# Paired attention: the second head's transposed probabilities are copied out of PSUM by VectorE, the first head's by ScalarE

## The chip, the cores and the metric

The kernel runs on one core of a Trainium2 chip. Its engines are TensorE (PE, with PEld for the loading of weights), VectorE (DVE), ScalarE (ACT), GpSimd (POOL) and SyncE (SP), which issues DMAs. Each engine works through its own list of instructions in order; they meet by semaphores. The metric is the time of one execution on the device in microseconds; below stands the median of several runs.

## The reference, cut to what matters

Three transformer blocks follow one another on one sequence of 512 tokens, width 1024. The change touches three attentions of the second and third block:

```
# block 2, each of 8 heads (2 key-value groups), three branches, added with gates:
s = q @ k^T;  s = s + mask;  p = softmax(s) * gate;  o += p @ v
#   compressed branch: 31 keys;  selected and window branch: keys up to the query (causal)
# block 3, neighbourhood attention, 8 heads of 64:  p = softmax(q k^T + bias), o = p v
# block 3, latent attention, 8 heads, q and k of 96, v of 64:
s = jnp.einsum('bqhd,bkhd->bhqk', q_blk, k).astype(jnp.float32) * scale
p = jax.nn.softmax(s, axis=-1)
return jnp.einsum('bhqk,bkhd->bqhd', p.astype(v.dtype), v)
```

Everything is float32. The kernel computes two heads side by side (a pair), and each branch ends in p @ v, for which p has to stand with the keys on the partitions.

## The kernel before, in words

`phase_attention_pairs` is called three times: for the sparse attention of block 2 ("nsa", which this document calls the sparse stage), for the neighbourhood attention ("na") and for the latent attention ("mla"). Each call has 4 pairs of heads. Its work is a list of items. An item is one branch of one pair for one tile of 128 queries: 16 items in the neighbourhood and the latent stage, all 512 keys wide. In the sparse stage a pair has 9 items: the compressed branch for all four query tiles at once (a "whole" item, 31 keys), and then for each query tile the selected and the window branch with 128, 256, 384 and 512 keys; 36 items in all.

What happens to item x, and where it stands in the code:

- TensorE, `scores` (L2369; L2363 for a whole item): the products q k^T of both heads, into PSUM banks 0 and 1 or 2 and 3, by turns.
- VectorE, `before` (L2448 and L2450; L2436 to L2441 for a whole item): adds the bias where there is one, in PSUM, and reduces to the negated maximum.
- ScalarE, `exponential` (L2523; L2518): exponential from PSUM to SBUF, one instruction for each head, with the row sums.
- VectorE, `after` (L2471 to L2481; L2462 to L2467): the reciprocal of the sums, the gate where there is one, and the scaling of the probabilities by it, one instruction for each head.
- TensorE, `turn` (L2385; L2380): transposes the probabilities in blocks of 128x128, the first head into PSUM bank 4, the second into bank 5.
- ScalarE, `copy` (L2538; L2534): copies both banks to SBUF by one instruction.
- TensorE, `product` (L2406, L2401): multiplies by v and adds in bank 6 (or 6 and 7).
- VectorE, `evacuate` (L2488, L2490): once for each pair, the output from PSUM to SBUF.

The order on each engine is written out by hand. On TensorE it is, for each x: `turn(x)`, `scores(x + 2)`, `product(x - 1)`. On VectorE: `after(x + 1)`, `before(x + 2)`, at some x `evacuate`. On ScalarE: `copy(x)`, `exponential(x + 2)`. Banks 4 and 5 have only one copy each, so `turn(x)` waits until the transposes of x - 1 are copied:

```
pe.wait_ge(s("att_prob").sem, s("att_prob").at(x + 1))
if x >= 1:
    pe.wait_ge(s("att_copied").sem, s("att_copied").at(x))
```

In the sparse and the neighbourhood stage the `fill` (class `FillTiles`) adds products of a later weight matrix on TensorE between these steps (L249 to L251, in PSUM bank 7). In the neighbourhood stage each item but the last has two such pieces, in the sparse stage one piece stands behind 16 of the 36 items. Its other parts are on ScalarE (`take`, L3089 and L3090 or L3266, and the split of a weight tile, L208), on VectorE (`gate`, L3094, L3098, in the sparse stage alone) and on GpSimd (L219). The latent stage has no fill.

Of the kernel before, what the change touches and what calls it, by code (L numbers as in the profile page):

```python
# [8 lines left out]
ACT = mybir.ActivationFunctionType  # L9
# [3 lines left out]
P = 128  # L13
T = 512
# [2246 lines left out]
def phase_attention_pairs(K, label, pairs, p_unit, pt_unit, load=None, fill=None, x_back=False, whole_units=None):  # L2261
# [19 lines left out]
    def is_whole(x):  # L2281
        return items[x][1] is None
# [50 lines left out]
    def cols(at, x):  # L2333
        return K.small[:, at + 2 * (x % 4):at + 2 * (x % 4) + 2]

    with nc.Block() as block:
        @block.sync
# [16 lines left out]
        def _(pe):  # L2354
# [17 lines left out]
            def turn(x):  # L2372
                pe.wait_ge(s("att_prob").sem, s("att_prob").at(x + 1))
                if x >= 1:
                    pe.wait_ge(s("att_copied").sem, s("att_copied").at(x))
                if is_whole(x):
                    p = rows_of_eight(prob(x)[:, 0, :wide(x)], x)
# [11 lines left out]
            def product(x):  # L2389
                c, i, b = items[x]  # L2390
                if is_whole(x):
                    return
                pe.wait_ge(s("att_copied").sem, s("att_copied").at(x + 1))
                if c >= OUTS and first_of(x):
                    pe.wait_ge(s("att_out").sem, s("att_out").at(c - OUTS + 1))
# [34 lines left out]
        def _(dve):  # L2430
# [65 lines left out]
            before(1)  # L2496
            after(0)
            for x in range(n):
                if x + 1 < n:
                    after(x + 1)  # L2500
                if x + 2 < n:
                    before(x + 2)
                c = items[x][0] - 1
                if c >= 0 and x == ends[c] + OUTS:
                    evacuate(c)
                if fill:
                    fill.gate(dve, x)
# [3 lines left out]
        def _(act):  # L2511
# [16 lines left out]
            def copy(x):  # L2528
                act.wait_ge(s("att_turned").sem, s("att_turned").at(x + 1))
                if x >= 2 and products(x - 2):  # L2530
                    act.wait_ge(s("att_pv").sem, s("att_pv").at(products(x - 2)))
                if is_whole(x):
                    w = br(x)["width"](0)
                    nc.scalar.activation(turned(x)[:w], K.ps[:w, 4:6, :], ACT.Copy).then_inc(s("att_copied").sem, s("att_copied").n())  # L2534
                    return
                bl = blocks(x)
                w = bl[-1][1]
                nc.scalar.activation(turned(x)[:w, :, :P * len(bl)], K.ps[:w, 4:6, :P * len(bl)],  # L2538
                                     ACT.Copy).then_inc(s("att_copied").sem, s("att_copied").n())
            exponential(0)  # L2540
# [967 lines left out]
```

## Time and profile before

| | |
|---|---|
| median of 3 runs | 2966.19 us (2963.69 to 2966.8) |
| profiled execution, its own time | 2958.57 us |
| span in its trace | 2956.8 us |
| TensorE busy | 2800.1 us, 95% |
| VectorE busy | 1032.5 us, 35% |
| ScalarE busy | 971.9 us, 33% |
| mean granted clock of TensorE | 0.97 |
| sparse stage | about 1909 to 2067 us |
| neighbourhood stage | about 2207 to 2350 us |
| latent stage | about 2402 to 2472 us |

The span goes from the first to the last instruction. A busy share is a mean over stages with different limits: that an engine is busy for a third of the span does not say that it has idle time in the stage that is asked about. The granted clock is 1.00 at the full level of TensorE (2.4 GHz) and 0.50 at the lower one (1.2 GHz); a value between is a mixture over the stretch. Durations are those of single instructions; two that follow on one engine overlap a little, so what an instruction costs in a full queue is the distance of the starts.

### The profile page before, as it was taken

How to read it: one execution, taken by the hardware profiler on the slowest of the kernel's cores; microseconds unless marked ns; L12 is line 12 of the kernel's file. 1: busy time of each engine (PE TensorE's matmuls, PEld its weight loads, DVE VectorE, ACT ScalarE, POOL GpSimd, SP SyncE). 2: the span in 40 equal slices, each digit the busy share in tenths (PEclk: the TensorE clock that was granted, in tenths of full speed). 3: DMA queues.
4: the chain of work that ended last, by engine and by line, in shares of the span. 5: the costliest groups of instructions: out<-in, count | busy, mean ns of one | idle time of the engine just before them, and what ended most of it. 6: DMA issues, size and time to landing. Idle time of an engine off the chain costs nothing. (4 is left out here: it accounts for less than half of the span.)

```text
span 2956.8 us, 38020 instructions
## 1 busy us (share of the span) xinstructions
PE 2800.1 (95%) x15612; PEld 2198.0 (74%) x15612; DVE 1032.5 (35%) x1680; ACT 971.9 (33%) x1386; POOL 1162.8 (39%) x394
## 2 busy tenths in 40 slices
PE   8999999999989998999999899798999989999998
PEld 7887878788768787678878687366787637688876
DVE  2110123989343560331110401566303345511103
ACT  3221232233553424342211421255224445422212
POOL 4444453455442256164434541111332211544443
PEclk9999999999999999999999999899999989999999
DMA  4222232234300323122222223200331101222221
GB/s 161 99 99 86 100 114 71 92 118 146 118 27 31 143 100 129 43 82 90 98 100 87 98 98 147 81 29 22 143 114 57 68 29 58 71 101 98 100 95 62
DMA packets 42129, 266.49 MB, mean 90 GB/s; under 512 B 4240, under 2 KB 5648, under 8 KB 14096
## 3 DMA queue, kind: packets, MB, share of 16 engines
q1 hardware_dynamic: 38400, 256.28, 24.0%
q10 hardware_dynamic: 3600, 8.39, 0.7%
q8 instruction: 94, 1.54, 0.2%
q14 instruction: 35, 0.29, 0.0%
HBM read 247.87 MB, written 16.78 MB: 90 GB/s over the span
## 5 line engine op out<-in xcount | busy, mean ns | idle before, releaser
L219 POOL TENSOR_TENSOR weights_lo<-weights_raw,weights_hi 128x2048 fp32r<-128x2048 f32 x193 | 899.7, 4662 | 1460.6 <-ACT weights_hi L208 1460.6
L249 PE MATMUL psum<-x_hi,weights_hi 128*128 128x512 f32 x2274 | 901.2, 396 | 8.1 <-POOL weights_lo L219 3.1
L250 PE MATMUL psum<-x_lo,weights_hi 128*128 128x512 f32 x2274 | 891.0, 392 | 0.0
L251 PE MATMUL psum<-x_hi,weights_lo 128*128 128x512 f32 x2274 | 890.3, 392 | 0.0
L208 ACT ACTIVATE weights_hi<-weights_raw 128x2048 fp32r<-128x2048 f32 x193 | 369.6, 1915 | 766.9 <-PE psum L251 729.1
L249 PEld LDWEIGHTS psum<-x_hi,weights_hi 128*128 128x128 f32 x2274 | 431.0, 190 | 120.4 <-issue 26.0
L251 PEld LDWEIGHTS psum<-x_hi,weights_lo 128*128 128x128 f32 x2274 | 430.6, 189 | 91.3
L250 PEld LDWEIGHTS psum<-x_lo,weights_hi 128*128 128x128 f32 x2274 | 431.4, 190 | 88.6 <-issue 0.7
L472 DVE SCALAR_TENSOR_TENSOR arena<-arena,psum 128x512 f32<-128x512 f32 x66 | 45.4, 688 | 565.6 <-PE psum L251 558.6
L249 PE MATMUL psum<-h_hi,weights_hi 128*128 (+1 forms) x528 | 208.4, 395 | 7.3 <-PEq L429 7.3
L250 PE MATMUL psum<-h_lo,weights_hi 128*128 (+1 forms) x528 | 206.7, 391 | 0.0
L251 PE MATMUL psum<-h_hi,weights_lo 128*128 (+1 forms) x528 | 206.5, 391 | 0.0
L1140 DVE SCALAR_TENSOR_TENSOR psum<-arena,vecs,psum 128x511 f32<-128x511 f32 (+17 forms) x240 | 159.5, 734 | 11.7 <-ACT arena L1097 9.0
L546 DVE SCALAR_TENSOR_TENSOR arena<-arena,psum 128x512 f32<-128x512 f32 x24 | 16.5, 688 | 323.3 <-PE psum L251 323.3
L249 PEld LDWEIGHTS psum<-h_hi,weights_hi 128*128 128x128 f32 x528 | 99.8, 189 | 30.0 <-issue 9.2
L250 PEld LDWEIGHTS psum<-h_lo,weights_hi 128*128 128x128 f32 x528 | 100.0, 189 | 21.3 <-issue 0.7
L251 PEld LDWEIGHTS psum<-h_hi,weights_lo 128*128 128x128 f32 x528 | 99.9, 189 | 21.0
L461 ACT ACTIVATE arena<-psum 128x512 f32<-128x512 f32 x66 | 39.5, 598 | 230.0 <-PE psum L251 224.7
L2523 ACT ACTIVATE arena<-psum,small 128x512 f32<-128x512 f32 (+3 forms) x96 | 55.0, 580 | 127.9 <-DVE small L2450 127.9
L2448 DVE TENSOR_TENSOR psum<-psum,arena 128x256 f32<-128x256 f32 (+1 forms) x48 | 33.4, 696 | 151.4 <-PE psum L2369 151.3
L2369 PE MATMUL psum<-arena 64*128 64x512 f32 (+4 forms) x256 | 80.6, 589 | 3.7 <-PEq L2672 2.7
L249 PE MATMUL psum<-rounded,weights_hi 128*128 128x512 f32 x190 | 76.6, 403 | 5.8 <-DVE rounded L408 3.5
(396 smaller groups left out, 3320.7 us busy)
## 6 DMA issues: line engine op xcount, KB each, us to landing
weights_raw<-in_stream SPq DMA_DIRECT2D x201, 1024.0 KB, 4.8
keep_gates<-arena ACTq DMA_DIRECT2D x24, 256.0 KB, 2.0
arena<-keep_gates SPq DMA_DIRECT2D x3, 2048.0 KB, 9.0
arena<-keep_x SPq DMA_DIRECT2D x3, 2048.0 KB, 8.7
keep_x<-arena SPq DMA_DIRECT2D x2, 2048.0 KB, 9.2
arena<-in_w_k SPq DMA_DIRECT2D x2, 2048.0 KB, 9.0
arena<-in_na_bias SPq DMA_DIRECT2D x1, 3584.0 KB, 11.4
keep_x<-arena ACTq DMA_DIRECT2D x1, 2048.0 KB, 6.7
```

What stands on the lines that cost most here:

```text
L208: K.nc.scalar.activation(K.whi[:, slot, :, :], K.raw[:, slot, :, :], ACT.Copy).then_inc(K.s("hi_ready").sem, 1)
L219: K.nc.gpsimd.tensor_tensor(K.wlo[:, 1 - slot, :, :], K.raw[:, 1 - slot, :, :], K.whi[:, 1 - slot, :, :].bitcast(F32), ALU.subtract).then_ ...
L249: K.nc.tensor.matmul(out, whi, xhi, start=start, stop=False)
L250: K.nc.tensor.matmul(out, whi, xlo, start=False, stop=False)
L251: return K.nc.tensor.matmul(out, wlo, xhi, start=False, stop=stop)
L461: nc.scalar.activation(sg[:, slot, :], K.ps[:, 2 * slot, :], ACT.Silu).then_inc(silu.sem, silu.n(1, times))
L472: nc.vector.scalar_tensor_tensor(h[:, slot, :], sg[:, slot, :], weight, K.ps[:, 2 * slot + 1, :], ALU.mult, ALU.mult).then_inc(h_ready.sem ...
L546: nc.vector.scalar_tensor_tensor(K.A[:, m, :], K.A[:, m, :], ALPHA, K.ps[:, m, :], ALU.mult, ALU.add).then_inc(s("sum_taken").sem, s("sum_ ...
L1140: ins = nc.vector.scalar_tensor_tensor(acc[:, back:], K.A[:, 8 + c, :T - back], w, acc[:, back:], ALU.mult, ALU.add)
L2369: last = nc.tensor.matmul(K.ps[:, scores_bank(x) + side, :w], q, k[:, :w], start=True, stop=True)
L2448: nc.vector.tensor_tensor(out, out, bias, ALU.add).then_inc(s("att_bias").sem, s("att_bias").n())
L2523: last = nc.scalar.activation(prob(x)[:, side, :w], K.ps[:, b + side, :w], ACT.Exp, bias=cols(PMAX, x)[:, side:side + 1], accum_out=cols(P ...
```

## The change

The helper `copied(x)` gives the partitions and the columns of item x that are to be copied, and `copy_wait` the waits that the copy had. ScalarE's copy now takes the first head alone (bank 4). VectorE has a new `copy_other(x)`, which takes the second head (bank 5) and signals by a semaphore of its own, `att_copied_1`. In VectorE's loop it stands behind `after(x + 1)` and ahead of `before(x + 2)`. TensorE waits for both semaphores before `turn` and before `product`. The lines behind the new helpers move by 8 to 10 (for example L2450 becomes L2460, L2481 becomes L2491; the new copy is L2511).

```diff
--- before.py
+++ after.py
@@ -2333,6 +2333,14 @@
     def cols(at, x):
         return K.small[:, at + 2 * (x % 4):at + 2 * (x % 4) + 2]
 
+    def copied(x):
+        return (br(x)["width"](0), T) if is_whole(x) else (blocks(x)[-1][1], P * len(blocks(x)))
+
+    def copy_wait(eng, x):
+        eng.wait_ge(s("att_turned").sem, s("att_turned").at(x + 1))
+        if x >= 2 and products(x - 2):
+            eng.wait_ge(s("att_pv").sem, s("att_pv").at(products(x - 2)))
+
     with nc.Block() as block:
         @block.sync
         def _(sp):
@@ -2373,6 +2381,7 @@
                 pe.wait_ge(s("att_prob").sem, s("att_prob").at(x + 1))
                 if x >= 1:
                     pe.wait_ge(s("att_copied").sem, s("att_copied").at(x))
+                    pe.wait_ge(s("att_copied_1").sem, s("att_copied_1").at(x))
                 if is_whole(x):
                     p = rows_of_eight(prob(x)[:, 0, :wide(x)], x)
                     for i in range(NT):
@@ -2391,6 +2400,7 @@
                 if is_whole(x):
                     return
                 pe.wait_ge(s("att_copied").sem, s("att_copied").at(x + 1))
+                pe.wait_ge(s("att_copied_1").sem, s("att_copied_1").at(x + 1))
                 if c >= OUTS and first_of(x):
                     pe.wait_ge(s("att_out").sem, s("att_out").at(c - OUTS + 1))
                 opens = b == min(range(len(pairs[c]["branches"])), key=lambda u: (bool(pairs[c]["branches"][u].get("whole")), u))
@@ -2495,9 +2505,15 @@
             before(0)
             before(1)
             after(0)
+            def copy_other(x):
+                copy_wait(dve, x)
+                w, n_cols = copied(x)
+                nc.vector.tensor_copy(turned(x)[:w, 1, :n_cols], K.ps[:w, 5, :n_cols]).then_inc(
+                    s("att_copied_1").sem, s("att_copied_1").n())
             for x in range(n):
                 if x + 1 < n:
                     after(x + 1)
+                copy_other(x)
                 if x + 2 < n:
                     before(x + 2)
                 c = items[x][0] - 1
@@ -2526,17 +2542,10 @@
                 last.then_inc(s("att_exp").sem, s("att_exp").n())
 
             def copy(x):
-                act.wait_ge(s("att_turned").sem, s("att_turned").at(x + 1))
-                if x >= 2 and products(x - 2):
-                    act.wait_ge(s("att_pv").sem, s("att_pv").at(products(x - 2)))
-                if is_whole(x):
-                    w = br(x)["width"](0)
-                    nc.scalar.activation(turned(x)[:w], K.ps[:w, 4:6, :], ACT.Copy).then_inc(s("att_copied").sem, s("att_copied").n())
-                    return
-                bl = blocks(x)
-                w = bl[-1][1]
-                nc.scalar.activation(turned(x)[:w, :, :P * len(bl)], K.ps[:w, 4:6, :P * len(bl)],
-                                     ACT.Copy).then_inc(s("att_copied").sem, s("att_copied").n())
+                copy_wait(act, x)
+                w, n_cols = copied(x)
+                nc.scalar.activation(turned(x)[:w, 0, :n_cols], K.ps[:w, 4, :n_cols], ACT.Copy).then_inc(
+                    s("att_copied").sem, s("att_copied").n())
             exponential(0)
             exponential(1)
             if fill:
```

How VectorE's list changes in the latent stage, from the scalings of item 1 on (the tile pair_scratch holds probabilities and their transposes). Before:

```order
L2471 RECIPROCAL small<-small 128x2 [waits att_exp]
L2481 TENSOR_SCALAR pair_scratch<-pair_scratch,small 128x512 [waits att_dve]
L2481 TENSOR_SCALAR pair_scratch<-pair_scratch,small 128x512
L2450 TENSOR_REDUCE small<-psum 128x2 [waits att_scores]
L2471 RECIPROCAL small<-small 128x2 [waits att_exp]
L2481 TENSOR_SCALAR pair_scratch<-pair_scratch,small 128x512 [waits att_dve]
L2481 TENSOR_SCALAR pair_scratch<-pair_scratch,small 128x512
L2450 TENSOR_REDUCE small<-psum 128x2 [waits att_scores]
```

Now, from the same place:

```order
L2481 RECIPROCAL small<-small 128x2 [waits att_exp]
L2491 TENSOR_SCALAR pair_scratch<-pair_scratch,small 128x512 [waits att_dve]
L2491 TENSOR_SCALAR pair_scratch<-pair_scratch,small 128x512
L2511 COPY pair_scratch<-psum 128x512 [waits att_turned]
L2460 TENSOR_REDUCE small<-psum 128x2 [waits att_scores]
L2481 RECIPROCAL small<-small 128x2 [waits att_exp]
L2491 TENSOR_SCALAR pair_scratch<-pair_scratch,small 128x512 [waits att_dve]
L2491 TENSOR_SCALAR pair_scratch<-pair_scratch,small 128x512
L2511 COPY pair_scratch<-psum 128x512 [waits att_turned]
L2460 TENSOR_REDUCE small<-psum 128x2 [waits att_scores]
```

A COPY of 128x512 stands between the two scalings of one item and the reduction of the next, once for each item.

VectorE's list in the sparse stage where one pair ends and the next begins with its whole item (arena holds probabilities and transposes, L2436 or L2446 is the first instruction of the whole item). Before:

```order
L2481 TENSOR_SCALAR arena<-arena,small 128x512 [waits att_dve]
L2481 TENSOR_SCALAR arena<-arena,small 128x512
L2436 TENSOR_TENSOR psum<-psum,arena 128x2x124 [waits att_scores]
L2438 TENSOR_REDUCE small<-psum 128x8 [waits att_bias]
L2441 TENSOR_TENSOR psum<-psum,small 128x2x124 [waits att_bias]
L2462 TENSOR_REDUCE small<-arena 128x8 [waits att_exp]
L2463 TENSOR_TENSOR arena<-arena 128x248 [waits att_dve]
L2464 RECIPROCAL small<-small 128x8 [waits att_dve]
L2466 TENSOR_TENSOR small<-small 128x8 [waits att_dve]
L2467 TENSOR_TENSOR arena<-arena,small 128x248 [waits att_dve]
L2448 TENSOR_TENSOR psum<-psum,arena 128x2x128 [waits att_scores]
L2450 TENSOR_REDUCE small<-psum 128x2 [waits att_bias]
```

Now:

```order
L2491 TENSOR_SCALAR arena<-arena,small 128x512 [waits att_dve]
L2491 TENSOR_SCALAR arena<-arena,small 128x512
L2511 COPY arena<-psum 128x512 [waits att_pv,att_turned]
L2446 TENSOR_TENSOR psum<-psum,arena 128x2x124 [waits att_scores]
L2448 TENSOR_REDUCE small<-psum 128x8 [waits att_bias]
L2451 TENSOR_TENSOR psum<-psum,small 128x2x124 [waits att_bias]
L2472 TENSOR_REDUCE small<-arena 128x8 [waits att_exp]
L2473 TENSOR_TENSOR arena<-arena 128x248 [waits att_dve]
L2474 RECIPROCAL small<-small 128x8 [waits att_dve]
L2476 TENSOR_TENSOR small<-small 128x8 [waits att_dve]
L2477 TENSOR_TENSOR arena<-arena,small 128x248 [waits att_dve]
L2511 COPY arena<-psum 128x512 [waits att_pv,att_turned]
```

One copy stands ahead of the whole item's bias addition and one behind its last scaling, ahead of the addition of the item after it.

## Rows read from the trace of the kernel before

**Rows 1.** The page: busy time of each engine, us (share) xinstructions.
```profile
PE 2800.1 (95%) x15612; PEld 2198.0 (74%) x15612; DVE 1032.5 (35%) x1680; ACT 971.9 (33%) x1386; POOL 1162.8 (39%) x394
```

**Rows 2.** Stretches: us; busy of PE, PEld, DVE, ACT, POOL (xcount); clock; DMA; GB/s.
```profile
1908.00:2067.00 159.00, 140.50 (x960) 97.70 (x960) 102.64 (x241) 77.92 (x190) 18.05 (x4) 0.89 0.11 42
1965.00:1977.00 12.00, 9.50 (x44) 6.23 (x43) 8.34 (x15) 5.75 (x13) 4.51 (x1) 0.72 0.23 88
2198.00:2350.00 152.00, 149.55 (x870) 108.53 (x868) 58.15 (x84) 63.74 (x107) 41.36 (x9) 1.00 0.18 67
...
2420.00:2471.90 51.90, 49.87 (x396) 31.88 (x394) 30.14 (x56) 31.74 (x66) 0.00 (x0) 1.00 0.00 1
1112.00:1120.00 8.00, 5.47 (x46) 5.27 (x45) 0.00 (x0) 6.06 (x9) 5.82 (x2) 1.00 0.33 122
```

**Rows 3.** Waits, 1908 to 2067: us in total, times, longest.
```profile
PE psum L2385 <- ACT arena L2538: 12.4, 8, 2.5
```

**Rows 4.** Latent stage in time: start, length, engine, line, [idle before].
```profile
2454.04 0.69 ACT L2523 ACTIVATE pair_scratch<-psum,small 128x512 f32<-128x512 f32 x1 [1.37 <-DVE small L2450]
...
2455.38 1.02 ACT L2538 ACTIVATE pair_scratch<-psum 128x1024 f32<-128x1024 f32 x1
2455.52 0.17 DVE L2471 RECIPROCAL small<-small 128x2 f32<-128x2 f32 x1 [1.51 <-ACT pair_scratch L2523]
2455.72 0.88 DVE L2481 TENSOR_SCALAR pair_scratch<-pair_scratch,small 128x512 f32<-128x512 f32 x2
...
2456.52 1.22 DVE L2450 TENSOR_REDUCE small<-psum 128x2 f32<-128x1024 f32 x1
...
2457.00 1.09 PE L2385 MATMUL psum<-mats,pair_scratch 128*128 128x128 f32 x8
2457.77 0.69 ACT L2523 ACTIVATE pair_scratch<-psum,small 128x512 f32<-128x512 f32 x1 [1.37 <-DVE small L2450]
...
2460.77 1.09 PE L2385 MATMUL psum<-mats,pair_scratch 128*128 128x128 f32 x8
```

**Rows 5.** Neighbourhood stage in time: a copy from PSUM and what follows it.
```profile
2329.94 0.69 DVE L2490 COPY arena<-psum 128x512 f32<-128x512 f32 x1 [1.49 <-PE psum L2406]
2330.55 0.15 DVE L2471 RECIPROCAL small<-small 128x2 f32<-128x2 f32 x1
```

**Rows 6.** VectorE by shape, 1908 to 2067: busy us, mean ns, idle before.
```profile
L2450 DVE TENSOR_REDUCE small<-psum 128x2 f32<-128x512 f32 x8 | 5.5, 692 | 0.3
...
L2450 DVE TENSOR_REDUCE small<-psum 128x2 f32<-128x256 f32 x8 | 3.4, 425 | 0.3
```

**Rows 7.** Latent stage in time: the start, and the last copy.
```profile
2415.46 1.23 DVE L2450 TENSOR_REDUCE small<-psum 128x2 f32<-128x1024 f32 x1 [2.98 <-PE psum L2369]
...
2468.99 1.02 ACT L2538 ACTIVATE pair_scratch<-psum 128x1024 f32<-128x1024 f32 x1 [1.39 <-PE psum L2385]
```

**Rows 8.** Neighbourhood stage in time: the bias addition.
```profile
2334.79 1.23 DVE L2448 TENSOR_TENSOR psum<-psum,arena 128x1024 f32<-128x1024 f32 x1 [3.17 <-PE psum L2369]
```

**Rows 9.** Sparse stage in time: second to third pair, and the first pair's place.
```profile
1940.20 0.43 DVE L2448 TENSOR_TENSOR psum<-psum,arena 128x256 f32<-128x256 f32 x1
...
1977.88 0.43 DVE L2448 TENSOR_TENSOR psum<-psum,arena 128x256 f32<-128x256 f32 x1 [1.52 <-PE psum L2369]
...
1986.30 1.04 ACT L2538 ACTIVATE arena<-psum 128x1024 f32<-128x1024 f32 x1
...
1987.48 1.07 PE L2385 MATMUL psum<-mats,arena 128*128 128x128 f32 x8 [0.35 <-ACT arena L2538]
...
1989.79 0.42 DVE L2467 TENSOR_TENSOR arena<-arena,small 128x248 f32<-128x248 f32 x1
...
1990.29 1.06 PE L2380 MATMUL psum<-mats,arena 128*31 128x128 f32 x8
```

**Rows 10.** Sparse stage in time: the wait behind the weight split.
```profile
1965.19 1.92 ACT L208 ACTIVATE weights_hi<-weights_raw 128x2048 fp32r<-128x2048 f32 x1
...
1967.75 1.08 PE L2385 MATMUL psum<-mats,arena 128*128 128x128 f32 x4 [2.50 <-ACT arena L2538]
```

## The prediction

> **What bounds the kernel now.** TensorE is busy for 95% of the span [rows 1], so the first question is whether the three stages that run the paired attention are bound by it too. The view by stretches answers it [rows 2]. The sparse pairs (1908 to 2067) have TensorE busy 140.5 of 159 us, VectorE 102.6 and ScalarE 77.9, and the granted clock is 0.89. The neighbourhood pairs (2198 to 2350) have TensorE busy 149.6 of 152 us and VectorE only 58.2. The latent pairs, from 2420 to 2471.9, have TensorE busy 49.9 of 51.9 us, VectorE and ScalarE 30 and 32. So I read the waits next. In the sparse stage TensorE waits 12.4 us in 8 times for ScalarE's copy [rows 3]: the copy does stand on the path there at some places.
>
> Last, the order in time, which shows what busy shares hide. One item of the latent stage reads [rows 4]: exponential on ScalarE at 2454.04; VectorE's reciprocal at 2455.52, when the exponential's sums are there; two scalings at 2455.72; the reduction of the next item at 2456.52; the next exponential at 2457.77, which had idled 1.37 us for that reduction. The steps are 1.48 + 0.20 + 0.80 + 1.25 = 3.73 us and they close a circle: VectorE to ScalarE and back. TensorE's own circle is as long, 3.77 us (2457.00 to 2460.77). So this stage has two bounds of the same length, and ScalarE's copy (2455.38 to 2456.40) lies in ScalarE's idle time before the exponential. It is free where it is. On VectorE nothing in the circle is idle except the wait for the exponential itself.
>
> **The change, part by part.** ScalarE's 68 copies of both heads (36 + 16 + 16 items) become copies of one head; 68 copies of the other head are added to VectorE. TensorE gets a second semaphore to wait for before each set of transposes and each product.
>
> *Price of one VectorE copy.* The kernel before has the same operation in the evacuation: 128x512 from PSUM, 0.69 us long; the reciprocal queued behind it starts 0.61 us after it [rows 5]. So a 512-wide copy holds VectorE for 0.61 us. For narrower ones the reductions from PSUM give the slope: 0.692 us at 512 elements and 0.425 at 256 [rows 6]; both ends agree with the copy at 512. Less the same 0.08 of overlap this is 0.34 at 256, 0.48 at 384, 0.21 at 128.
>
> *Where it is queued.* It stands between the scalings of item x+1 and the reduction of item x+2, so behind it wait the reduction, then the exponential of x+2, then the reciprocal of x+2. Its own inputs, the transposes of x, are over by then, since TensorE begins them 0.5 us after the start of the reduction one item earlier (2456.52 and 2457.00, 1.09 us long).
>
> *Latent stage.* The circle grows by 0.61 to 4.34 us and TensorE's 3.77 is no longer the bound. The copy of item 0 hides in the slow start, where VectorE idles 2.98 us for scores [rows 7]. The copies of items 1 to 13 are followed by a reduction and count: 13 x 0.61 = 7.9 us. The copy of item 14 stands before the last transposes, +0.6. At the end the last product waits for ScalarE's copy of 1.02 us at 2468.99 [rows 7]; now the longer half is VectorE's 0.69, -0.3. Sum +8.2 us.
>
> *Neighbourhood stage.* TensorE is the bound, with weight products between its attention steps. VectorE idles 3.17 us before the bias addition waiting for scores [rows 8], and a 0.61 copy fits in; if that cover were gone, it would be 14 x 0.61 = 8.5 us. Only the tail gains 0.3. So -0.3 us.
>
> *Sparse stage.* Here some items have a weight product behind them and some not. VectorE falls behind through each copy and catches up when TensorE is long. I walk the change of a pair, from the second to the third [rows 9]. At 1977.88 VectorE idles 1.52 us for scores; this absorbs the copies before it. From there none is absorbed: the copy of the next item (384 wide, 0.48) delays the last reduction and exponential; the copy of the item behind it (512 wide, 0.61) must end before TensorE's transposes at 1987.48, and these start at 1988.0 in place of 1987.48: ScalarE's half is done by 1987.4, VectorE's at 1987.9. It also pushes the whole softmax of the compressed branch. The third (0.61) stands straight behind that softmax (its last scaling is at 1989.79), and the transposes at 1990.29 now need it. 0.48 + 0.61 + 0.61 = 1.7 us on TensorE, at two of the three changes of pair. The first pair has no such idle time at its place (1940.20, in the same rows): there 0.34 + 0.48 come on top, 2.5 us. The tail has one 0.48. Sum 2.5 + 1.7 + 1.7 + 0.5 = 6.4 us. The wait of 2.5 us for ScalarE's copy [rows 10], one in each of the four pairs and most of the 12.4, stays: a weight split of 1.92 us stands ahead of the copy, and the half copy saves 0.2, which the copy added on VectorE before the split takes back. Bounds for this stage: if TensorE's weight products hide all, -1.6 (0.2 saved at each of eight waits); if every copy counted, 32 copies of 0.21 to 0.61 us and 4 of 0.61, 15.5 us. I take 6.4 because the rows in order of time give it step by step.
>
> The second wait on TensorE's instructions has no row. Its bounds are nothing, and an estimate from rows 4, where 0.03 us lie between the reduction's end (2457.74) and the exponential that waits for it: times 131 (67 sets of transposes, 64 products), 3.9 us, most of it beside other waits. I take nothing.
>
> **Sum.** 6.4 - 0.3 + 8.2 = +14.3 us. On the profiled execution (2958.57 us, span 2956.8) this gives 2972.9. That execution is 7.6 us under the median of the runs, 2966.19; the forecast is for the median: 2966.2 + 14.3 = 2980.5 us.
>
> **Rivals.** *A, the clock falls in the latent stage.* TensorE now idles 0.57 us in each 4.34. After the long waits of the sparse stage the granted clock of a stretch was 0.72 [rows 2], a mixture of the levels 2.4 and 1.2 GHz. At such a mean TensorE's circle is 3.77/0.72 = 5.2 us, 0.9 over the new bound, times 12 items +11: 2991. At the lower level throughout it is 7.5, +38. Against it: with TensorE busy 5.47 of 8 us (1112 to 1120) the clock stayed at 1.00 [rows 2], and the new share would be 87%. The Trainium skill (TensorE: Matmul & The Clock Gate, Part 4) says that transposes do not count as busy in the way that matmuls do; by this the counted share would be nearer 65%, and the clock might fall already. The stretch 2420 to 2471.9, whose transposes are a quarter of its work, shows 1.00 and speaks against it. Chance 0.09.
>
> *B, only the latent stage pays.* The weight products absorb the sparse stage's delays, since TensorE there would also be slower than I walk it. 2966.2 + 8.2 - 0.3 = 2974.1. Against it: no weight product stands between the transposes at 1987.48 and those at 1990.29 [rows 9], where I lay most of the cost. Chance 0.10.
>
> *C, faster.* TensorE waits for a ScalarE copy 8 times in the sparse stage, 12.4 us [rows 3]. If halving the copy halves these waits and VectorE's copies fall in its own idle time, the gain is 6.2 us: 2960.0. It decides wherever VectorE reaches its copy before ScalarE would have ended the full one. Beside this stands a sentence of the Trainium skill (Perfetto Trace Analysis, Optimizing Scalar/DVE Operations): where the two engines are not saturated but cause bubbles on others, breaking up instructions may let work end sooner. The trace agrees on the bubbles and not on the idle time: VectorE stands in the same circle. Chance 0.05.
>
> *D, no change.* The copies fit in the time in which VectorE waits for the exponential (1.51 us of idle time ahead of the reciprocal [rows 4]). This would need a copy queued behind the reduction; it is queued ahead of it. 2966. Chance 0.08.
>
> **How the numbers follow.** The forecast has 0.68 and its own range is 2974 to 2987: the latent term is firm within 1 us, the sparse term may be 1 to 12. A adds the upper side to 2991, B lies at the lower edge. The range from 2971 to 2993 leaves out C, D and the worse part of A and B, about 0.2. A measurement of this kernel can tell 0.2%, 5.9 us. Faster: C, 0.05. Within 0.2%: D and a part of B, 0.10. Slower: the rest, 0.85.
>
> **What would show it.** In the latent stage the circle (exponential to exponential) should be 4.3 to 4.4 us, with a VectorE copy of 0.69 straight behind two scalings and no idle before the reduction; TensorE's transposes should wait about 0.5 us each for VectorE's copy, clock 1.00. In the sparse stage the transposes of the compressed branch should wait over 1 us for VectorE's copy, at 3 places, and the stage should be some 6 us longer. The neighbourhood stage should be unchanged. The forecast is wrong if VectorE idles before the reduction in the latent stage (then the circle was not the bound), if a copy takes other than 0.69, or if the clock falls there.

## The result and the profile after

The changed kernel takes 2977.53 us (median of 7 runs, 2972.19 to 2980.39), the kernel before 2961.8 us in the 7 runs that stand beside it (2955.05 to 2966.8). The ratio is 1.006, with a 95% interval of 1.0049 to 1.0071: slower by 0.6%, or 17.8 us (14.5 to 21); the two medians lie 15.7 us apart. The forecast was +14.3 us, 2980.5 us, slower.

The profiled execution took 2979.91 us, its span is 2978.1 us, 21.3 longer than the span before. The page shows 68 more instructions on VectorE and its busy time up by 35 us, ScalarE's down by 25, TensorE's the same within 4 [rows 1]:

```profile
span 2978.1 us, 38205 instructions
PE 2804.0 (94%) x15612; PEld 2204.3 (74%) x15612; DVE 1067.8 (36%) x1748; ACT 946.6 (32%) x1386; POOL 1161.5 (39%) x394
```

TensorE has the same 15612 matmuls in the same order in both kernels, so the k-th can be set against the k-th, and the difference of their starts shows where the 21.3 us arise. All stage lengths below are read in this way, from the stage's first transposes (sparse stage) or first scores to its last product:

| stretch | before, us | after, us | difference |
|---|---|---|---|
| up to the sparse stage's first transposes | to 1915.4 | to 1919.8 | +4.4 |
| sparse stage | 1915.4 to 2065.8 | 1919.8 to 2077.8 | +7.6 |
| from there to the neighbourhood stage | to 2207.4 | to 2216.6 | -2.8 |
| neighbourhood stage | 2207.4 to 2349.2 | 2216.6 to 2358.2 | -0.2 |
| from there to the latent stage | to 2402.1 | to 2409.7 | -1.4 |
| latent stage | 2402.1 to 2470.9 | 2409.7 to 2488.2 | +9.7 |
| behind it | to 2942.1 | to 2963.4 | +4.0 |

The three stages make +17.0 us. The +4.4 lies ahead of the first changed instruction and is not the change's. The other three stretches outside the stages have the same instructions in both kernels and differ all the same. The experiments below show them again: -2.8 and -1.4 where the sparse stage alone is changed, +4.0 where the latent stage alone is. Here they nearly cancel.

The latent stage in order of time, two steps of the circle (columns: start, length, engine, line, operation, idle time before it):

```profile
2463.35 0.69 ACT L2539 ACTIVATE pair_scratch<-psum,small 128x512 f32<-128x512 f32 x1 [2.40 <-DVE small L2460]
...
2464.69 0.59 ACT L2547 ACTIVATE pair_scratch<-psum 128x512 f32<-128x512 f32 x1
2464.83 0.17 DVE L2481 RECIPROCAL small<-small 128x2 f32<-128x2 f32 x1 [0.92 <-ACT pair_scratch L2539]
2465.03 0.88 DVE L2491 TENSOR_SCALAR pair_scratch<-pair_scratch,small 128x512 f32<-128x512 f32 x2
...
2465.83 0.68 DVE L2511 COPY pair_scratch<-psum 128x512 f32<-128x512 f32 x1
2466.43 1.22 DVE L2460 TENSOR_REDUCE small<-psum 128x2 f32<-128x1024 f32 x1
2466.66 1.06 PE L2394 MATMUL psum<-mats,pair_scratch 128*128 128x128 f32 x8 [0.52 <-DVE pair_scratch L2511]
...
2467.68 0.69 ACT L2539 ACTIVATE pair_scratch<-psum,small 128x512 f32<-128x512 f32 x1 [2.40 <-DVE small L2460]
```

These rows answer [rows 4]. The exponential starts 4.33 us after the one before it, where it was 3.73. The only new piece is the 0.60 us from the copy's start (2465.83) to the reduction's (2466.43). Nothing on VectorE is idle between scaling, copy and reduction. ScalarE now idles 2.40 us before the exponential and not 1.37: the 0.43 us that its shorter copy gave back (0.59 in place of 1.02) and the 0.60 of the longer circle both went into waiting for VectorE. TensorE waits 0.52 us before each set of transposes, and VectorE's copy is named as what ended the wait.

The end of the stage has something that [rows 7] did not have:

```profile
2483.14 0.68 DVE L2511 COPY pair_scratch<-psum 128x512 f32<-128x512 f32 x1
2483.97 1.94 PE L2394 MATMUL psum<-mats,pair_scratch 128*128 128x128 f32 x8 [2.24 <-DVE pair_scratch L2511]
2485.84 2.63 PE L2416 MATMUL psum<-pair_scratch,arena 128*64 128x128 f32 x32
...
2485.95 0.60 ACT L2547 ACTIVATE pair_scratch<-psum 128x512 f32<-128x512 f32 x1 [3.35 <-PE psum L2394]
2485.95 0.69 DVE L2511 COPY pair_scratch<-psum 128x512 f32<-128x512 f32 x1 [2.13 <-PE psum L2394]
```

Eight transposes take 1.94 us where they take 1.06 in the rows above: behind a wait of 2.24 us (1.21 us at the same place before) TensorE runs at the lower of its two levels (1.2 GHz). The view by stretches gives its granted clock (the third number from the right; 1.00 is 2.4 GHz):

```profile
2440.00:2480.00 40.00, 34.80 (x260) 21.60 (x257) 27.27 (x49) 17.41 (x45) 0.00 (x0) 1.00 0.00 1
2480.00:2490.00 10.00, 6.24 (x63) 5.29 (x61) 4.72 (x10) 3.02 (x7) 0.00 (x0) 0.83 0.00 0
```

The clock stays at 1.00 through the circle, with TensorE busy for 87% of the time, and falls only at the end.

The change of pair in the sparse stage, which answers [rows 9]:

```profile
1989.24 0.55 DVE L2511 COPY arena<-psum 128x384 f32<-128x384 f32 x1
...
1993.72 0.61 ACT L2547 ACTIVATE arena<-psum 128x512 f32<-128x512 f32 x1
1994.10 0.68 DVE L2511 COPY arena<-psum 128x512 f32<-128x512 f32 x1
...
1994.93 1.06 PE L2394 MATMUL psum<-mats,arena 128*128 128x128 f32 x8 [0.88 <-DVE arena L2511]
...
1998.14 0.68 DVE L2511 COPY arena<-psum 128x512 f32<-128x512 f32 x1
...
1998.97 1.03 PE L2389 MATMUL psum<-mats,arena 128*31 128x128 f32 x8 [1.17 <-DVE arena L2511]
```

The three copies stand where they were expected. ScalarE's half ends at 1994.33, VectorE's at 1994.78, and TensorE waits for the later. The transposes of the compressed branch wait 1.17 us at each of the three changes of pair, and not at all before. In the whole stage TensorE waits 11.0 us for VectorE's copies, and 9.7 for ScalarE's four late ones, which were most of 12.4 before.

By the k-th matmuls the sparse stage's pairs are longer by 2.49, 1.77, 1.08 and 2.23 us. The last pair has the lower clock too: its last 32 products take 3.45 us, behind a wait of 1.89 us for VectorE's copy, where they took 1.97 before.

```profile
2073.08 1.06 PE L2394 MATMUL psum<-mats,arena 128*128 128x128 f32 x8 [1.89 <-DVE arena L2511]
...
2074.57 3.45 PE L2416 MATMUL psum<-arena 128*64 128x128 f32 x32
```

The third pair has the opposite. Its long wait for the copy behind the weight split is 2.43 us (2.50 before), but the clock does not fall behind it. This is the stretch behind that wait, in the kernel before and in the changed one:

```profile
2005.00:2012.00 7.00, 6.57 (x26) 4.09 (x27) 5.46 (x7) 2.45 (x7) 4.38 (x1) 0.51 0.21 64
```

```profile
2012.00:2018.00 6.00, 3.99 (x27) 2.71 (x28) 4.44 (x5) 3.31 (x7) 4.28 (x1) 1.00 0.00 0
```

Matmul by matmul TensorE gains 3.0 us there. It gives 2.2 back, nearly all of it in two waits for VectorE's copies (0.17 and 1.75 us before transposes that did not wait before). The change of pair then costs 2.0, and the sum is the 1.08. So a pair's number mixes copies and clock, and only the first two pairs are nearly free of the clock.

### The profile page after: what moved, and what is told of

It is laid out like the page before. It is cut to its first block and busy times, and to the rows that moved or that the text cites. A ratio compares the mean times of both kernels' runs of the same rounds, so it can differ in the third digit from the quotient of the medians.

```text
span 2978.1 us, 38205 instructions
## 1 busy us (share of the span) xinstructions
PE 2804.0 (94%) x15612; PEld 2204.3 (74%) x15612; DVE 1067.8 (36%) x1748; ACT 946.6 (32%) x1386; POOL 1161.5 (39%) x394
## 5 line engine op out<-in xcount | busy, mean ns | idle before, releaser
L2539 ACT ACTIVATE arena<-psum,small 128x512 f32<-128x512 f32 (+3 forms) x96 | 54.9, 579 | 152.4 <-DVE small L2460 152.4
```

What stands on the lines that cost most here:

```text
L2539: last = nc.scalar.activation(prob(x)[:, side, :w], K.ps[:, b + side, :w], ACT.Exp, bias=cols(PMAX, x)[:, side:side + 1], accum_out=cols(P ...
```

## The experiments

Two explanations compete. **The circle:** VectorE's copy stands in a circle of dependent work (scaling, reduction, exponential, reciprocal) and lengthens it, wherever nothing on VectorE is idle. **The rivals:** VectorE's larger load as such, the second semaphore on TensorE's instructions, or TensorE's clock. Each kernel below is the kernel before with the copy's engine chosen for each item; times are compared with runs of the kernel before on the same chip, and each difference of a stage is read between the same matmuls.

**One stage at a time.** The edit is the choice of engine ("both" is the split of the change, with VectorE's copy at its place):

```diff
+    MODES = {"nsa": lambda x: "act", "na": lambda x: "act", "mla": lambda x: "both"}
```

> Two heads' copies are split between ScalarE and VectorE in the latent stage alone; the two other stages are as before. Theory 1 (VectorE's copy lies in the circle of reduction, exponential and scaling): the circle is 4.33 us in place of 3.73, the last transposes of the stage start 8.3 us later than before. Theory 2 (part of the loss is TensorE's clock at the stage's end, where the wait before the last transposes grew from 1.2 to 2.2 us): the last 8 transposes take 1.9 us and not 1.1, and the stage ends 9.3 us later; without it 8.0. Rival (the loss of the latent stage comes from delays that the sparse stage hands on): under 3 us. Time against the kernel before: +8 to +10 us, ratio about 1.003.

Measured: ratio 1.0051 (1.0034 to 1.0067). The latent stage is 9.6 us longer, the other two stages are the same within 0.1. The last transposes start 8.4 us later with respect to the stage's start, the rest comes in these transposes and the last products, at the lower clock. The delay of the sparse stage has no part in it. Behind the stage another 4.0 us are lost in this profile, as in that of the changed kernel.

> Split copies in the sparse stage alone. Theory 1: each change of pair loses 1.1 to 2.6 us, the stage is 7 us longer (2.5 in the first pair, 1.7 in the second), ratio about 1.0024. Rival (weight products hide it all and what the changed kernel lost there is the clock): under 2 us by the order of the matmuls where the clock is 1.00.

Measured: ratio 1.0014 (1.0004 to 1.0024), the stage +7.6 us, by pairs 2.53, 1.75, 1.09 and 2.23, the numbers of the changed kernel again. Directly behind the stage 2.8 us come back: before, TensorE ran the first weight products there at the lower clock, now at the full one. Another 1.4 come back ahead of the latent stage, where three products run at the full level that ran at the lower one before. So of 7.6 us in the stage some 3.5 are left in the profile and some 4 in the time, and both are seen in the changed kernel too (the -2.8 and the -1.4 of the table).

> Split copies in the neighbourhood stage alone. Theory 1: VectorE's idle time of 3 us per item hides the copy; the stage is 0.3 to 0.5 us shorter (tail), time the same within 0.1%. Rival (the second wait on TensorE's instructions costs 0.03 us each): 31 waits, +0.9 us in the stage.

Measured: ratio 1.0002 (0.9993 to 1.0012), the stage -0.3 us. VectorE's idle time hides the copies, and the second wait on 31 of TensorE's instructions costs nothing that the bound engine shows: 0.9 us were expected of it. That rival falls.

**The place of the copy in VectorE's list.** The same work with the same semaphores, at three places:

```diff
             for x in range(n):
+                if PLACE == "ahead":
+                    copy_other(x)
                 if x + 1 < n:
                     after(x + 1)
+                if PLACE == "between":
+                    copy_other(x)
                 if x + 2 < n:
                     before(x + 2)
+                if PLACE == "behind":
+                    copy_other(x)
```

> Split copies in the latent stage alone, VectorE's copy ahead of the reciprocal and scalings of the next item. Theory 1: stage as long as before within 0.3 us, 9.7 us shorter than with the copy behind the scalings. On what follows the stage: if the 4 us that were lost behind the latent stage by three kernels so far are the clock's phase and not the change, this kernel may have them or not, and its time lies within 4 us of the kernel before.

Measured: ratio 0.9993 (0.9982 to 1.0003); the stage is 0.2 us shorter than before. VectorE's list in the latent stage of this kernel (lines moved, COPY L2527 is the new copy):

```profile
2462.60 0.69 ACT L2560 ACTIVATE pair_scratch<-psum,small 128x512 f32<-128x512 f32 x1 [1.80 <-DVE small L2472]
...
2462.95 0.69 DVE L2527 COPY pair_scratch<-psum 128x512 f32<-128x512 f32 x1 [0.39 <-PE psum L2407]
...
2464.08 0.17 DVE L2493 RECIPROCAL small<-small 128x2 f32<-128x2 f32 x1 [0.43 <-ACT pair_scratch L2560]
2464.28 0.89 DVE L2503 TENSOR_SCALAR pair_scratch<-pair_scratch,small 128x512 f32<-128x512 f32 x2
...
2465.08 1.22 DVE L2472 TENSOR_REDUCE small<-psum 128x2 f32<-128x1024 f32 x1
```

The copy runs while the exponential does; the reciprocal still comes 1.48 us after the exponential's start. The idle time of 1.51 us of [rows 4] has become 0.39 + 0.69 + 0.43. Load as such is no cause in this stage.

> Split copies in the latent stage alone, VectorE's copy of item x behind the reduction of item x+2. Theory 1: now another circle closes: transposes, scores, reduction, copy, transposes. From rows of the kernels before and after it is 0.93 + 1.88 + 0.05 + 1.14 + 0.69 + 0.1 = 4.8 us, so the stage is some 14 us longer than before, more than with the copy ahead of the reduction (9.7). Rival (what counts is VectorE's busy time, wherever the copy stands): the circle is 4.33 us as there. Second rival (the copy behind the reduction lies in idle time and is free): 3.77.

Measured: ratio 1.0068 (1.0049 to 1.0086), the stage +15.9 us. The circle is 4.79 us and another one:

```profile
2460.63 1.23 DVE L2472 TENSOR_REDUCE small<-psum 128x2 f32<-128x1024 f32 x1 [0.96 <-PE psum L2391]
2461.77 0.68 DVE L2527 COPY pair_scratch<-psum 128x512 f32<-128x512 f32 x1
...
2462.60 1.06 PE L2407 MATMUL psum<-mats,pair_scratch 128*128 128x128 f32 x8 [0.98 <-DVE pair_scratch L2527]
...
2463.50 1.88 PE L2391 MATMUL psum<-arena 96*128 96x512 f32 x4
...
2465.42 1.22 DVE L2472 TENSOR_REDUCE small<-psum 128x2 f32<-128x1024 f32 x1 [0.96 <-PE psum L2391]
```

The reduction waits for the scores, these stand behind the transposes, the transposes wait for the copy, and the copy is queued behind the reduction. From 2460.63 to 2465.42 nothing is left over. The circle of ScalarE has slack now (VectorE idles before the reduction and after it), which is why the copy's 0.6 us cannot simply be added to 3.73.

> Split copies in all three stages, but VectorE's copy of item x stands ahead of the reciprocal and scalings of item x+1 and not behind them. Theory 1: in the latent stage VectorE idles 1.5 us at that place for the exponential, and the transposes of x are over, so the circle is 3.73 us again and the stage as long as before, less 0.3 at its end. In the sparse stage the copy waits for the transposes, which come late behind a weight product; there -2 to +4 us. Total -3 to +4 us against the kernel before, so some 15 us faster than the changed kernel. Rival (the loss is the work itself on VectorE, wherever it stands, or the second wait of TensorE): the latent stage is +8 us as in the changed kernel.

Measured: ratio 0.9996 (0.9986 to 1.0006). Latent stage -0.1 us, neighbourhood stage -0.2, sparse stage -0.7 (by pairs +0.8, -1.1, +0.9, -1.3). The same division of the copies as in the change, without its loss. In the latent and the neighbourhood stage this is the place in the list alone. In the sparse stage the clock takes part: in the second and the fourth pair it does not fall behind the long wait as it does before, and these are the two with -1.1 and -1.3. In the first pair, where the clock is the same in all three kernels, the place took the loss from 2.5 to 0.8 us.

**Twice the suspected cost.** VectorE makes its copy in the latent stage twice, the second when the first has ended:

```diff
+                if label == "mla":
+                    nc.vector.tensor_copy(turned(x)[:w, 1:2, :n_cols], K.ps[:w, 5:6, :n_cols]).then_inc(
+                        s("att_dve").sem, s("att_dve").n())
+                    dve.wait_ge(s("att_dve").sem, s("att_dve").base + s("att_dve").pending)
```

> Split copies in the latent stage alone, and VectorE makes its copy twice, the second after the first has ended. Theory 1: each item costs one more 0.72 us, the circle is 5.05 us, the stage's last transposes start 8.3 + 13 x 0.72 = 17.7 us later than before. Rival (the circle has slack for part of it): under 4.9. On the clock: TensorE idles 1.3 of 5.05 us; if the granted clock falls within the stage its transposes take 1.9 and not 1.1 us.

Measured: ratio 1.0082 (1.0063 to 1.0101), the stage +19.9 us, the last transposes 18.6 us later with respect to the stage's start. Transposes start every 5.05 us:

```profile
2459.73 1.06 PE L2407 MATMUL psum<-mats,pair_scratch 128*128 128x128 f32 x8 [1.24 <-DVE pair_scratch L2531]
...
2464.78 1.06 PE L2407 MATMUL psum<-mats,pair_scratch 128*128 128x128 f32 x8 [1.25 <-DVE pair_scratch L2531]
```

and the granted clock is 1.00 in the 20 us from 2440 although TensorE is busy for 15.0 of 20 us:

```profile
2440.00:2460.00 20.00, 15.03 (x113) 9.22 (x112) 14.27 (x26) 7.74 (x20) 0.00 (x0) 1.00 0.00 1
```

0.72 us for each copy without overlap, 0.60 with it: there is no slack in the circle. The clock as a cause within the circle falls.

**The change of pair.** Split copies in the sparse stage, but the last two items of each pair stay with ScalarE:

```diff
+    MODES = {"nsa": lambda x: "act" if x % 9 in (7, 8) else "both", "na": lambda x: "act", "mla": lambda x: "act"}
```

> Split copies in the sparse stage alone, except for the last two items of each pair (512 keys wide), whose copies are ScalarE's as before. Theory 1 (at a change of pair three VectorE copies add up with nothing that absorbs them, 0.48 + 0.61 + 0.61): two of the three are gone, so a pair loses 0.5 us (the first 1.3) where it lost 1.8 (2.5). Stage +2.5 us in place of +7.6. Rival (the loss is spread over all items, or is the second wait): +5 us or more.

Measured: ratio 0.9993 (0.9982 to 1.0004), the stage +0.8 us, by pairs 1.28, -0.15, -0.17, -0.13. So 6.7 of the 7.6 us are gone with eight copies of 36, but not all of it is theirs: 2.5 us were expected to stay, and 0.8 did, because the clock took part. In the first pair it is the same in this kernel, in the changed one and before. There the two copies at the end carried 1.2 us, as laid out (0.61 + 0.61), and the other 1.28 is what 0.34 + 0.48 + 0.48 had given. In the trace it stands in two waits: 0.58 us for a copy of VectorE (at 1940.42) and 1.06 in place of 0.35 for its scalings (at 1950.20). In the other three pairs the first of these waits is 1.75 to 1.82 us, and the second is there too. What hides them is that the clock does not fall behind the long wait of 2.4 us, as it does before: in the third pair TensorE gains 3.0 us by that and waits 2.8 longer. So the two last copies of a pair cost 1.25 us where the clock is alike (first and third pair, 1.25 and 1.26), and it is not shown that the other copies cost nothing in the last three pairs.

**The wait of 2.5 us.** The copy is on TensorE's path at four places of the sparse stage, behind a weight split [rows 10]. Two kernels ask what that wait is worth. In the first VectorE copies both heads at these four items and ScalarE all others:

```diff
+    MODES = {"nsa": lambda x: "dve" if x in (3, 12, 21, 30) else "act", "na": lambda x: "act", "mla": lambda x: "act"}
```

> No copy is split. VectorE copies both heads at the four items of the sparse stage (3, 12, 21 and 30) whose copy on ScalarE stands behind a weight split; all other copies are ScalarE's as before. Theory 1: TensorE's wait of 2.5 us falls to 0.8, and the clock does not fall behind it, so each pair is 2 to 3.5 us shorter; next the gate multiplication on VectorE, which waits for GpSimd's product to end, is late. Sum -8 to -13 us. Rival (the exponential behind the copy or VectorE's lateness eats it): -2 to +2 us.

Measured: ratio 0.9976 (0.9967 to 0.9986), the stage -3.7 us. It has the lowest ratio of the study. TensorE's wait fell and another came:

```profile
1970.55 0.63 PE L2407 MATMUL psum<-mats,arena 128*128 128x128 f32 x4 [0.89 <-DVE arena L2527]
...
1971.60 4.58 POOL L219 TENSOR_TENSOR weights_lo<-weights_raw,weights_hi 128x2048 fp32r<-128x2048 f32 x1 [31.53 <-ACT weights_hi L208]
...
1973.23 2.96 DVE L2496 TENSOR_TENSOR small<-small 128x2 f32<-128x2 f32 x1
...
1976.23 0.75 DVE L2503 TENSOR_SCALAR arena<-arena,small 128x384 f32<-128x384 f32 x2
...
1977.04 0.88 PE L2407 MATMUL psum<-mats,arena 128*128 128x128 f32 x6 [1.13 <-DVE arena L2503]
```

The gate multiplication of 128x2 on VectorE, elsewhere 0.16 us, takes 2.96 and ends with GpSimd's product (1971.60 + 4.58). The scalings behind it are late, and TensorE waits 1.13 us for them. In all it now waits 13.3 us for VectorE's scalings and 3.4 for its four copies, where 12.4 were for ScalarE's. The gain goes with the clock, which is 0.96 from 1908 to 2067 and was 0.89 [rows 2]. So 3.7 us came of the 8 to 13 that were expected.

In the second all copies stay with ScalarE and the weight split comes one item later, in both stages with weight products (`split` is new and holds what is taken out of `take`):

```diff
                 if fill:
+                    fill.split(act, x - 1)
                     fill.take(act, x)
```

> All copies are ScalarE's as in the kernel before; ScalarE's split of a weight tile in the two stages with weight products comes one item later, behind the copy and the exponential that it stood ahead of. Theory 1 (the waits of 2.5 us before four sets of transposes in the sparse stage were the split ahead of the copy, and no matter of the copy's size): they fall to 0.6 us or less, and the clock stays at 1.00 behind them; the sparse stage is 8 to 14 us shorter. Rival (something else is as late, GpSimd's hold on VectorE's gate multiplication or the next weight product): 0 to -4 us, as in the kernel where VectorE takes these four copies (-3.7 in the stage).

Measured: ratio 1.0177 (1.0163 to 1.0191), against what was expected. The wait before the transposes did fall, from 2.50 to 0.66 us, and yet the sparse stage is 0.1 us longer:

```profile
1966.60 0.63 PE L2412 MATMUL psum<-mats,arena 128*128 128x128 f32 x4 [0.66 <-ACT arena L2576]
...
1970.53 4.54 POOL L219 TENSOR_TENSOR weights_lo<-weights_raw,weights_hi 128x2048 fp32r<-128x2048 f32 x1 [32.21 <-ACT weights_hi L208]
1971.07 4.54 DVE L3135 SCALAR_TENSOR_TENSOR arena<-arena 128x512 f32<-128x512 f32 x1
...
1976.85 0.33 PE L2412 MATMUL psum<-mats,arena 128*128 128x128 f32 x1 [2.58 <-DVE arena L2508]
```

GpSimd's product moved with the split and met another VectorE instruction with two inputs in SBUF, which took 4.54 us and not 0.68; TensorE waits 2.58 us for what stands behind it. In the neighbourhood stage the later split makes GpSimd's product late for TensorE's weight products. This is most of the +54.7 us in the stage (columns: total us, times, longest; 2200 to 2410):

```profile
PEld psum L249 <- POOL weights_lo L219: 40.9, 7, 6.8
```

The rest is the clock behind these seven waits: TensorE is busy for 157.1 us with the matmuls that took 141.1 before, and its granted clock is 0.88 in the stage and was 1.00.

> The later weight split together with split copies in all stages, VectorE's ahead of the reciprocal. Theory 1: the gain of the later split, less or more 1 us in the sparse stage, and 0.2 to 0.3 us each at the end of the other two stages. Rival (VectorE's copy ahead of the scalings waits for late transposes once TensorE has less slack): some 4 us slower than with the later split alone.

Measured: ratio 1.0232 (1.0218 to 1.0246). The neighbourhood stage has the same +54.9 us, and the sparse stage is 13.4 us longer where it was 0.1 longer with the split alone: the rival's direction, and more than its 4 us. The trace shows what is late: TensorE waits for VectorE's scalings ahead of its transposes 16 times, 19.8 us, where with the split alone it was 4 times, 11.5 us. The granted clock of the stage falls from 0.93 to 0.88, and TensorE's busy time there rises from 135.8 to 142.2 us.

**A version from these parts.** VectorE takes the four copies of the sparse stage, and the two other stages have split copies with VectorE's ahead of the reciprocal.

> VectorE takes both heads' copies at the four items of the sparse stage behind a weight split (as in the run with -3.7 us there), and in the two other stages the copies are split with VectorE's ahead of the reciprocal (-0.2 us each at the stages' ends). Theory 1: -4.2 us in the three stages, ratio about 0.9975. Rival (the terms hinder one another): -2 us or less in the stages.

Measured: ratio 0.9989 (0.998 to 0.9997). The stages are -3.7, -0.2 and 0.0 us, -4.0 together. The parts add up in the stages, but the profile has +3.9 us behind the latent stage. In time it is not better than the kernel with the four copies alone (ratio 0.9976), whose profile has -3.7 in the stages and 0.0 behind; the two ratios are 3.8 us apart, about these 3.9.

## Why the prediction was right

The sign, the place and the mechanism were right, and the three terms stand as follows.

- **Price of a copy.** 0.61 us was taken from the evacuation; measured 0.60 from start to start, 0.68 long. By shape the copies take 0.285, 0.418, 0.553 and 0.685 us (128 to 512 columns), on the line that the reductions gave. The Trainium skill (Perfetto Trace Analysis, Optimizing Scalar/DVE Operations) gives VectorE a larger fixed time on PSUM, about 125 ns, than ScalarE, about 51. The durations here do not show that difference: at 128 columns the copies take 0.285 us on VectorE and 0.276 on ScalarE, and what sets them apart at 512 (0.685 and 0.60) is the time for each further column.
- **Latent stage**, forecast +8.2, measured +9.7. The circle (4.34 forecast, 4.33 measured) and the last transposes (+8.5 against 8.4 to 8.5) were right. The step that was mis-sized is the end. For it -0.3 was forecast, for the shorter last copy. Measured is +1.2: behind the longer wait before the last transposes, 2.24 us in place of 1.21, these and the products ran at the lower clock, in this kernel, in the one with the latent stage alone and in the one with two copies (there behind 2.96 us). That the length of the wait decides it is not shown. One of the prediction's own signs of being wrong, a clock that falls in this stage, came true here, for the last transposes and products alone.
- **Sparse stage**, forecast +6.4, measured +7.6: pairs 2.5, 1.7, 1.7, 0.5 against 2.49, 1.77, 1.08, 2.23. The walk in order of time was right for two pairs within 0.1. Its steps at the change of pair, 1.7 us, measured 1.8 to 2.0. What it did not have is the clock. In the third pair the clock did not fall behind the long wait, which gained 3.0 us and gave 2.2 back in waits for VectorE; in the last it fell for the last products, +1.6. As errors of the sum these are -0.6 and +1.7. That the sum for the stage comes out within 1.2 us is in part luck, since these two have opposite signs. In the first pair, where the clock is alike, the run without the last two copies confirms the terms: 1.25 us for these two (0.61 + 0.61) and 1.28 for the three ahead of them (0.34 + 0.48 + 0.48).
- **Neighbourhood stage**, forecast -0.3, measured -0.2.
- **Sum**, +14.3 against 17.0 in the stages and 17.8 (14.5 to 21) in the times. What is missing is the clock at the two ends, +1.5 and +1.7, less the 0.6 of the third pair. That the stages' sum and the times agree is luck as well: -4.1 us ahead of the neighbourhood and the latent stage and +4.0 behind the last cancel, and the forecast had neither. The absolute forecast, 2980.5, lies 3.0 us over the measured median of 2977.5, although its difference was too small, because the runs beside the changed kernel put the kernel before at 2961.8 and not at 2966.2. The bound for the second waits counts 131 instructions; there are 129 (65 sets of transposes and 64 products), which changes nothing in it, and no run shows a cost for them.

Of the rivals, A (clock) was wrong where it was laid: in the circle of the latent stage the clock is 1.00 with TensorE at 87%, and at 75% in the kernel with two copies. By the rule of the Trainium skill (TensorE: Matmul & The Clock Gate, Part 4) that transposes do not count as busy in the same way, the share without them would be 56% there ((3.77 - 0.93) of 5.05 us), and still it did not fall. It fell behind single waits of 2 to 3 us at the stage's end, in the same kernels. B (only the latent stage pays) is half true of the time: the sparse stage alone costs 0.14%, since 4.1 us come back behind it. C (faster) has a true core, TensorE's waits for ScalarE's copy at four places, but halving a copy does little for a copy that is late by a weight split: the longest wait went from 2.50 to 2.43 us. That breaking up an instruction lets work end sooner held here only where the second half stands in idle time of its engine: in the latent stage it cost nothing ahead of the reciprocal, and 0.60 us each time between scaling and reduction. D (hidden) is what the same change does with the copy one place earlier.

What is not settled is the 4.0 us behind the latent stage. It is about 4 us in the profiles of the changed kernel and of four experiments, 3 in one, 1.4 to 1.6 in two and none in five, and two of those with 4 us have a latent stage that is no longer than before. It comes in steps of about 1.2 us at points where TensorE starts a new weight product. In the profiles it goes with the clock (the first products at 2491 take 0.63 us each and took 0.39), and no run here shows what decides it. The part ahead of the sparse stage, where all kernels are the same, differs between profiles by up to 5.3 us.

## What to carry to other kernels

Work moved to a less busy engine is free only at a place in that engine's list where it is idle, and the busy share of a stage does not show such places: write down the circle of starts (here 1.48 + 0.20 + 0.80 + 1.25 us), see where the engine waits in it, and queue the new work directly ahead of that wait, if its input is there by then. Here one place earlier took back all of the 17 us in the stages (some of it in the sparse stage by the clock), and in the latent stage one place later cost 6 more. And where an engine waits for a copy, ask what stands ahead of the copy in its queue before making the copy itself smaller.

## What the runs showed of the hardware

- Two kinds of VectorE instruction with two SBUF inputs did not run beside GpSimd's product: 2.96 us for a 128x2 multiplication that takes 0.16 elsewhere, ending with GpSimd's, and 4.54 us for one of 128x512 that takes 0.68, ending 0.54 us behind it. A reciprocal of 128x2 (one input) ran in 0.17 us during the same product. The Trainium skill (SBUF — State Buffer, SBUF: two separate sides) describes this as an exclusive lock on a shared pair of ports for the whole instruction; both durations agree with it.
- TensorE's granted clock stayed at 1.00 through 12 waits of 1.24 us, one every 5.05 us. Behind single longer waits it fell in some cases and not in others, and their length does not tell which: it fell behind 1.89 and 2.24 us in the changed kernel and behind 1.68 in the one with four copies on VectorE; it did not behind 2.57 us in the kernel before (the first weight products behind the latent stage), 2.08 in the one without split copies at the change of pair, and 2.43 in the third pair of the changed kernel, while in its fourth pair the same 2.43 us were followed by a fall.
- Profiles of one and the same instruction stream differ by up to 5.3 us before the first changed instruction, in large part in steps of the clock. A difference of stages between the same matmuls repeats within 0.1 us (sparse stage +7.57 and +7.60, latent stage +9.67 and +9.64).
